# Reordering norms, evacuations and a cast ahead of the first stage of an eight-core decoder-layer kernel

**Profile.** The page is one execution under the profiler, slowest core; times in us unless marked ns, Lnnn a source line. Parts: engine busy times, 40 slices in busy tenths (PEclk is TensorE's granted clock), DMA queues, the critical chain, the costliest instruction groups (busy, mean ns, idle before and its releaser), DMA issues.

```text
span 1339.8 us, 21446 instructions; the slowest of 8 cores (1330.5 to 1339.8 us)
## 1 busy us (share of the span) xinstructions
PE 1258.8 (94%) x7694; PEld 689.0 (51%) x7694; DVE 679.4 (51%) x1241; ACT 533.3 (40%) x1069; POOL 86.1 (6%) x165
## 2 busy tenths in 40 slices
PE   1878999999899999999999999899999999999997
PEld 1445455666556655666654444445544444444443
DVE  1463342577733356666655423478632465655534
ACT  2554113765422235444443331566421255544212
POOL 3100000000100000000000000000000000000000
PEclk9998999999989999999999999999999999999999
DMA  8987025378684375334274673323627274432502
GB/s 140 163 206 122 0 40 94 54 114 135 104 188 64 63 146 107 64 63 80 40 182 75 159 145 63 64 32 64 134 56 126 44 139 77 88 64 41 101 16 110
DMA packets 35287, 126.19 MB, mean 94 GB/s; under 512 B 2796, under 2 KB 3052, under 8 KB 35184
## 3 DMA queue, kind: packets, MB, share of 16 engines
q0 software_dynamic: 27248, 97.93, 43.4%
q1 hardware_dynamic: 7936, 26.90, 5.8%
HBM read 214.34 MB, written 8.39 MB: 166 GB/s over the span
## 4 chain that ended last, share of the span: by engine, by line
PE 84%; DMA 6%; DVE 4%; issue 3%; ACT 2%; POOL 0%; DVEq 0%; ACTq 0%; SPq 0%; POOLq 0%
PE psum L548 56%; PE psum L1384 11%; PE psum L1231 4%; PE psum L890 4%; DMA arena<-xin 4%; PE psum L1500 2%; DVE arena L1079 1%; PE psum L507 1%; DMA xt<-xin 1%; DMA arena<-bada_row 1%; PE psum L753 1%; PE psum L952 1%; ACT sqj L458 1%; PE psum L954 0%; PE psum L963 0%
## 5 line engine op out<-in xcount | busy, mean ns | idle before, releaser
L548 PE MATMUL psum<-arena,wslot 128*128 128x512 bf16 (+1 forms) x4640 | 830.1, 338 | 7.7 <-DVE arena L1016 5.0
L548 PEld LDWEIGHTS psum<-arena,wslot 128*128 128x128 bf16 x4640 | 451.2, 98 | 356.8 <-issue 19.5
L1305 DVE SCALAR_TENSOR_TENSOR arena<-arena,pcol_t 128x1028 f32<-128x1028 f32 (+1 forms) x88 | 113.2, 1287 | 93.0 <-ACT arena L1302 88.5
L1384 PE MATMUL psum<-wslot,arena 128*128 128x512 bf16 x704 | 152.8, 379 | 1.7 <-ACT arena L528 1.7
L1167 ACT ACTIVATE arena<-psum,pcol_t 128x512 bf16<-128x512 f32 (+1 forms) x80 | 47.8, 603 | 162.6 <-PE psum L548 161.5
L1384 PEld LDWEIGHTS psum<-wslot,arena 128*128 128x128 bf16 x704 | 68.8, 98 | 84.0 <-issue 1.9
L1307 ACT ACTIVATE arena<-arena 128x1028 f32<-128x1028 f32 (+1 forms) x44 | 46.6, 1059 | 121.0 <-DVE arena L1305 121.0
L458 ACT ACTIVATE sqj<-arena 128x1024 bf16<-128x1024 f32 x40 | 42.2, 1055 | 93.2 <-DVE arena L1387 53.1
L1179 DVE TENSOR_TENSOR arena<-psum,arena 128x512 f32<-128x512 f32 (+1 forms) x40 | 23.4, 585 | 83.0 <-PE psum L548 82.1
L1231 PE MATMUL psum<-wslot,arena 128*128 128x512 bf16 (+1 forms) x272 | 60.3, 379 | 0.2 <-DVE arena L532 0.2
L890 PE MATMUL psum<-wslot,arena 128*128 128x512 bf16 (+1 forms) x272 | 59.3, 379 | 0.0
(11 more groups left out here) (201 smaller groups left out, 1095.9 us busy)
## 6 DMA issues: line engine op xcount, KB each, us to landing
wslot<-w_in POOLq DMA_DIRECT2D x32, 1024.0 KB, 11.9
arena<-xin SPq DMA_DIRECT2D x25, 512.0 KB, 16.4
wslot<-w_ada POOLq DMA_DIRECT2D x12, 1024.0 KB, 15.0
wslot<-w_up_a POOLq DMA_DIRECT2D x10, 1024.0 KB, 9.5
wslot<-w_up_g POOLq DMA_DIRECT2D x10, 1024.0 KB, 11.6
wslot<-w_down POOLq DMA_DIRECT2D x8, 1024.0 KB, 9.1
y<-arena SPq DMA_DIRECT2D x15, 512.0 KB, 2.7
wslot<-w_proj_conv POOLq DMA_DIRECT2D x4, 1024.0 KB, 13.9
```

The source lines that it names most:

```text
L548: S.op("pe", lambda e: e.matmul(psum[:, b, 0:n], lhsT=wv[:, k, wcol0:wcol0 + 128], rhs=src[:, k, t0:t0 + n], start=(k == 0), stop=(k == 7) ...
L1305: S.op("dve", lambda e: e.scalar_tensor_tensor(out=t3[:, T0:NT], in0=a_s[:, s_ + T0:s_ + NT], scalar=pcol[:, cw + s_:cw + s_ + 1], in1=t3[ ...
L1384: S.op("pe", lambda e: e.matmul(psum[:, b, :], lhsT=act_t[jj][:, t0:t0 + 128], rhs=wv[:, jj % 8, :], start=(jj == 0), stop=(jj == NFF - 1) ...
```

**Starting point.**

- median of 3 runs: 1341.28 us (lowest 1341.21)
- the profiled execution's own time: 1341.2 us
- its span, slowest core (core 2): 1339.8 us
- spans of the 8 cores: 1330.5 to 1339.8 us
- TensorE matmul busy: 1258.8 us, 94%
- VectorE busy: 679.4 us, 51%
- ScalarE busy: 533.3 us, 40%
- granted TensorE clock, core 2: 0.984

**Computes.**

```python
mod = silu(c) @ w_ada + b_ada
sh1, sc1, gt1, sh2, sc2, gt2 = split(mod)
h = rmsnorm(x, g_norm_mix) * (1 + sc1) + sh1
proj = h @ w_in + b_in            # xin, bg, cg, q, k, v, o, ig, fg, gate_c, gate_m
y_conv = bg * causal_dwconv(cg * xin)
hm = sigmoid(o) * rmsnorm(mlstm_chunkwise(q, k, v, ig, fg))
x = x + gt1 * (sigmoid(gate_c) * (y_conv @ w_proj_conv) + sigmoid(gate_m) * (hm @ w_proj_mlstm)) @ w_out
h = rmsnorm(x, g_norm_ffn) * (1 + sc2) + sh2
a, g = split(h @ w_up)
x = x + gt2 * ((silu(causal_dwconv(a)) * g) @ w_down)
return rmsnorm(x, g_final)
```

**Modification.** The norms of the front are queued in the prefix loop behind `sumsq` and `tgroup` of the same chunk, no longer ahead of them, at other chunks: 1, 2, 4, 6 and 7 tiles are normed by chunks 11 to 15 (before, 1 to 6 by chunks 10 to 15). The remaining two norms are queued before any of the front's transposes; before, three were queued behind the first group's. The ninth tile, which had used the first tile's place after that was transposed, gets a place of its own. ScalarE takes every second of the front's evacuations, no longer every third of a group's eight. The broadcast cast of the rms table (`sdb`) is queued behind the first stage's gate matmuls, before the projections and the chain of gate operations; it had stood behind them.

```diff
-        xfr = [at("E", 8192 + i * 2048, [128, D], BF16) for i in range(4)]
+        xfr = [at("E", 8192 + i * 2048, [128, D], BF16) for i in range(4)] + [at("F", 20480, [128, D], BF16)]
...
-        r_xfr = RL("xfr", 4)
+        r_xfr = RL("xfr", 5)
...
-            t_, r_ = (xnb[f], r_xnb[f]) if f < 4 else (xfr[f - 4], r_xfr[f - 4]) if f < 8 else (xnb[0], r_xnb[0])
+            t_, r_ = (xnb[f], r_xnb[f]) if f < 4 else (xfr[f - 4], r_xfr[f - 4])
...
         for c in range(NPF):
-            norm_upto((0, 0, 0, 0, 0, 0, 0, 0, 0, 0, 1, 2, 3, 4, 5, 6)[c])
             sumsq(*squares.get(c, ()))
             if c in (3, 7, 11):
                 tgroup(c // 4 + 1)
+            norm_upto((0, 0, 0, 0, 0, 0, 0, 0, 0, 0, 0, 1, 2, 4, 6, 7)[c])
             b = kproj(c)
...
+        norm_upto(9)
         for g in range(3):
             tiles = front_tiles[g * 3:g * 3 + 3]
-            transp(tiles, hT, LAY[0][0][g * 3][0], r_h0[g], G1, r_G1, SH1, 3)
-            norm_upto(9)
+            transp(tiles, hT, LAY[0][0][g * 3][0], r_h0[g], G1, r_G1, SH1)
         allow_w(1 << 30, r_xt[xbuf[8]])
         stage_gates(0, r_h0)
+        r_sdb = Res("sdb")
+        S.reuse([r_sdb], [r_shbc])
+        S.op("dve", lambda e: e.tensor_copy(out=sdb, in_=sdP[:].rearrange("p (c o) -> p c o", o=1).to_broadcast([128, NPF, 128])), reads=r_sdP, writes=[r_sdb])
...
         free_w(si_q)
...
-        r_sdb = Res("sdb")
-        S.reuse([r_sdb], [r_shbc])
-        S.op("dve", lambda e: e.tensor_copy(out=sdb, in_=sdP[:].rearrange("p (c o) -> p c o", o=1).to_broadcast([128, NPF, 128])), reads=r_sdP, writes=[r_sdb])
...
-        S.reuse(r_MT + [r_nsb] + r_shn, [r for i in range(2) for r in r_hTp[i]] + [r_shbc])
+        S.reuse(r_MT + [r_nsb] + r_shn, [r for i in range(2) for r in r_hTp[i]] + [r_shbc, r_xfr[4]])
```

**Estimate beforehand.** Before the first projections VectorE and ScalarE were taken to bind, behind the front TensorE. The front's 5.5 us and the cast's 0.6 made 6.1 us, lasting to the end: 1335.2 us, range 1331.5 to 1338.8.

**Outcome.** About level: a run takes 0.23% less time than it did.

The changed kernel took 1338.55 us beside 1342.09 us for the kernel before (medians of 13 runs each); some runs of both were slowed on one die or both and are left out of the ratio, which is 0.9977 with a 95% interval of 0.9967 to 0.9987. That is 0.23% of 1341 us, 3.1 us faster (1.7 to 4.4), half of the 6.1 us forecast; the time lies at the slow end of the stated range of 1331.5 to 1338.8.

The account below looks back on a forecast made before the run.

Parts of the forecast that it names:

- 5.5 of them from the front: End of the front: evacuations put ahead of the norms let VectorE begin at 74.48 instead of 78.16, ending near 100.2.
- behind the front the kernel is bound by TensorE and I expect the 6.1 us to last to the end: After the front: TensorE binds, so the whole 6.1 us gained lasts to the kernel's end, at 1335.2 us.
- VectorE's queue as the bound of the front: In the front: VectorE's remaining evacuations, additions, norms and gate operations, 24.7 us from 74.48, set its end at 99.2.
- late tiles: In the front: about 1 us added for row tiles that land late while VectorE waits.
- The starting point: Front's end before the change: its evacuations were taken to end at 99.77 + 5.94 = 105.71 us.
- The cast: Rms table cast: moving it takes 1.22 us from a TensorE wait, half beside ScalarE's exponential, so 0.6 us gained.
- At its new place … it costs nothing: Rms table cast ahead of the projections: TensorE has projections to run there, so the cast costs nothing.
- The slower case: Front: seventh to ninth tiles asked for later land late; VectorE and TensorE stand until some 8 us later: 1343 us.

**Why the prediction was right in the front and wrong behind it.**

The prediction had the direction and the mechanism in the front right, but twice the size: it forecast 6.1 us, 5.5 of them from the front and 0.6 from the cast, and 3.1 were measured.

- **The main cause of the measured outcome**: the front did end earlier, but TensorE could not use all of it, since a block of its own instructions came late. In front of the 67th of its 72 gate matmuls, which come just before the first projection, it stood 0.8 to 2.4 us on five of eight cores, while four 1 MB weight loads filled the DMA engines. With the same loads held back until those matmuls were done, the gap was gone on every core and the changed kernel was 6.4 us faster than the kernel before (ratio 0.9952, 0.9939 to 0.9966). In the kernel before, holding them back made no difference (1.0012, 0.9985 to 1.0039).
- **The step that failed** is "behind the front the kernel is bound by TensorE and I expect the 6.1 us to last to the end". The prediction took the end of VectorE's evacuations for the start of TensorE's projections, as it is before the change, where 0.6 to 1.0 us lie between them. After it, 0.9 to 4.1 us do: on the mean of the cores the front's end moved by 4.7 us and the first projection by 3.4. The old wait of 0.26 us for VectorE was no proof that TensorE had all else it needs by then. Before, the instruction packet that ends the gap had landed 4.1 to 8.5 us ahead of the 67th matmul. With the change TensorE is through the 66 matmuls in front of it some 4.5 us earlier (on the mean of the cores at 99.9 us and not at 104.3), but the packet comes no earlier: it begins at 93.2 to 100.3 us by core before and at 96.5 to 99.8 after.
- **The 6.4 us with the loads held back** are near the forecast 6.1, but this does not confirm its sum, for they hold gains that it did not have. In the profiled executions, on the mean of the cores, 4.6 us come from the earlier start of the first projection. Its first 23 matmuls then took 3.7 us and not 5.2, and the 144 state matmuls behind it 31.8 and not 32.8, both at a higher granted clock. Whatever decides that clock, the prediction did not look at it.
- **VectorE's queue as the bound of the front** held in the sum and only in part as a mechanism. What VectorE had left was put at 24.7 us plus about 1 us for late tiles; on the slowest core it was 26.0 us from the first of these evacuations (73.06) to the end of the last (99.04), 2.0 of them waits for ScalarE. But the cores began these evacuations at 72.5 to 75.3 us and all ended at 98.8 to 99.4: those that began early waited longer for ScalarE's roots (2.3 us on the earliest, 0.3 on the latest), and ScalarE for row tiles. So the loads of the tiles bound the early cores too.
- **The starting point** was one core's. The prediction took 105.7 us for the front's end, which was the latest core; the mean of the eight was 103.8. The latest core's front moved by 6.3 us (to 99.4) and the mean by 4.7, and the prediction did not ask which of them the time would follow.
- **The cast** of the rms table, moved ahead of the gate operations, was forecast to give 0.6 us. Alone it gave 1.1 us, within an interval from a gain of 2.4 us to a loss of 0.1, so its size in the total is not settled; the wait in front of the state matmuls became 0.6 us shorter, as forecast. "At its new place … it costs nothing" is wrong on cores whose projection runs at full clock: the chain of gate operations starts behind the cast, which takes 1.20 us, and TensorE waits 0.88 us for it, against none with the cast at its old place. The two lines below are TensorE on core 7, first with the cast at its old place and then with the whole change (its second profiled execution):

```profile
102.54 0.33 PE L578 MATMUL psum<-gm_logf,maskf 128*128 128x64 f32 x2
```

```profile
104.36 0.41 PE L578 MATMUL psum<-gm_logf,maskf 128*128 128x64 f32 x2 [0.88 <-DVE gm_logf L573]
```

- **The slower case** that the prediction named, tiles that land late because their loads are asked for later, did not happen: the norm of the last tile ended at 92.5 us on the slowest core.

With the reordering alone the gain was 2.1 us and with the cast alone 1.1, which add up to about the 3.1 of both. No view names the engine that an instruction packet is for. That the packet which lands just before the gap ends is TensorE's is concluded from the size of its queue's traffic, from its answer to the held loads, and from the 1.2 to 1.6 us by which the 67th matmul follows its end on every core that has a gap. Nor is it known when TensorE asks for that block.

The Trainium skill, in "Runtime: NRT & Kernel Launch", section "Instruction fetch mechanics", says that an engine's instructions come in blocks of 16 KiB through a DMA queue of its own, and that crossing into a new block is mostly hidden. The trace agrees on the size (1.05 MB in 64 packets, 16.4 KB each); the hiding fails in the changed kernel, by up to 2.4 us in front of the 67th gate matmul, and holds there with the large loads held back.

**What to carry to other kernels.**

When a wait of the engine that binds is shortened, look for what it does not wait for now only because it comes late: its own instructions, among others. Here it showed in a stretch of many short matmuls beside large loads. The sign was a gap at the same instruction on several cores, put down to "issue", with a packet of an instruction queue landing 1.2 to 1.6 us before its end. Loads that nobody needs for a while can be let go behind such a stretch: the first of these weights were read at about 171 us, some 80 us after the loads were let go. On top of the change that was worth another 3.3 us, and without the change nothing that could be measured.

**What was not expected of the hardware.**

The 144 state matmuls took 31.0 to 31.3 us at a granted clock of 1.00, or 32.6 to 32.9 us at 0.95 to 0.96. Behind a wait of some 2.65 us it was the longer time on 23 of 24 cores. Behind one of some 2.05 us it was the shorter on all 8 cores of one execution of the changed kernel, on 5 of 8 of another, on 5 of 8 with the loads held back, and on none with the cast moved alone. So the length of the wait in front does not decide it, and a difference of 1.7 us by core comes from that alone.
